# Row tiles 2 to 7 and weight halves in one queue, and a new order of the first stage's small work

## The diff under test

Row tiles 0 and 1 stay in SyncE's queue; 2 to 7 go to GpSimd's, in turns with the weight halves, and have semaphores of their own. The copy of transposed tile 2 goes from VectorE to ScalarE. TensorE does the first half of V(0) ahead of T(1). On ScalarE and VectorE the squares, means and copies stand ahead of gelus and statistics that they stood behind.

```diff
--- before.py
+++ after.py
@@ -190,8 +190,8 @@
             return [16] if j == 4 else [4 * j + i for i in range(4)]
 
 
-        HT_BY = {t: "hT_act" for t in (0, 4, 6, 8, 9, 10, 11, 16)}
-        HT_BY.update({t: "hT_dve" for t in (1, 2, 3, 5, 7, 12)})
+        HT_BY = {t: "hT_act" for t in (0, 2, 4, 6, 8, 9, 10, 11, 16)}
+        HT_BY.update({t: "hT_dve" for t in (1, 3, 5, 7, 12)})
         HT_BY.update({t: "hT_dma%d" % (t % 4) for t in (13, 14, 15)})
 
 
@@ -227,6 +227,10 @@
         MERGE = [(0, 0), (0, 1), (1, 0), (1, 1), (2, 0), (2, 1)] + [(m, si) for si in range(2, 5) for m in range(3)] + \
                 [(m, si) for m in range(3, 8) for si in range(5)]
         GATE_NO = {ms: 3 * i for i, ms in enumerate(MERGE)}
+
+        def x_by(t):
+
+            return "%s%d" % ("x_pool" if 2 <= t < 8 else "x_in", t % 4)
 
         def q_by(j):
 
@@ -594,8 +598,8 @@
             pe.wait_ge(*at("d_ident"))
             T(0)
             warm(3)
+            V(0, (0,))
             T(1)
-            V(0, (0,))
             V(1, (0,))
             T(2)
             V(0, (1,))
@@ -779,7 +783,7 @@
 
             def square(t):
 
-                act.wait_ge(*at("x_in%d" % (t % 4), t))
+                act.wait_ge(*at(x_by(t), t))
                 if t >= 4:
                     act.wait_ge(*at("mm_tr", t - 4))
                 up(fn(xnA[t % 4], xst[t % 4], AF.Square, accum_out=s_sq(t)), "sumsq", t)
@@ -911,18 +915,19 @@
             square(1)
             T(0)
             square(2)
+            T(2)
             square(3)
+            square(4)
             V(0)
             V(1)
-            square(4)
-            V(2)
             square(5)
             T(4)
+            V(2)
+            square(6)
             V(3)
-            square(6)
-            V(4)
             square(7)
             T(6)
+            V(4)
             V(5)
             V(6)
             V(7)
@@ -1286,24 +1291,23 @@
             T(1)
             mean(2)
             N(2)
-            T(2)
             mean(3)
             N(3)
+            mean(4)
             T(3)
-            mean(4)
             N(4)
-            V(0)
             mean(5)
             N(5)
-            V(1)
             T(5)
             mean(6)
+            V(0)
             N(6)
+            mean(7)
+            V(1)
+            N(7)
             V(2)
-            mean(7)
-            N(7)
+            T(7)
             V(3)
-            T(7)
             V(4)
             V(5)
             VF(0, 4)
@@ -1490,6 +1494,11 @@
             def load_half(nm, a):
                 dma(pool.dma_start(out=slots[slot_of[nm]][:, a * 2048:(a + 1) * 2048], in_=wpk[CH[nm]][:, a * 2048:(a + 1) * 2048]), *w_mark(nm, a))
 
+            def load_row(t):
+                if t >= 4:
+                    pool.wait_ge(*at("xn", t - 4))
+                dma(pool.dma_start(out=xst[t % 4], in_=xrow(t)), x_by(t), t)
+
             def rstd(t, n=1):
                 if t == 0:
                     pool.wait_ge(*at("const", "nhalf"))
@@ -1565,16 +1574,25 @@
                 up(tt(col(c + 2), col(c + 1), nhalf[:, 0:1], ALU.pow), "fin_rs", t)
 
             load_half("v", 0)
+            load_row(2)
             load_half("v", 1)
-            for t in range(6):
-                rstd(t)
-            pool.wait_ge(*at("x_in2", 6))
+            load_row(3)
+            rstd(0)
+            load_row(4)
+            rstd(1)
+            load_row(5)
+            rstd(2)
+            load_row(6)
+            rstd(3)
+            rstd(4)
+            load_row(7)
             load_half("pq", 0)
+            rstd(5)
             load_half("pq", 1)
             rstd(6)
             load_half("u", 0)
+            rstd(7)
             load_half("u", 1)
-            rstd(7)
             VF(0, 4)
             mask(0)
             rstd(8, 2)
@@ -1651,7 +1669,7 @@
             def load_row(t):
                 if t >= 4:
                     sp.wait_ge(*at("xn", t - 4))
-                dma(sp.dma_start(out=xst[t % 4], in_=xrow(t)), "x_in%d" % (t % 4), t)
+                dma(sp.dma_start(out=xst[t % 4], in_=xrow(t)), x_by(t), t)
 
             def load_wst(i):
                 dma(sp.dma_start(out=wsf[i], in_=wst[:, i * 512:(i + 1) * 512].rearrange("p (g i) -> p g i", g=4)), "d_wst%d" % i)
@@ -1663,7 +1681,7 @@
             def load_X(t):
                 dma(sp.dma_start(out=Xt(t), in_=xrow(t)), "X_in%d" % (t % 8), t)
 
-            for t in range(8):
+            for t in range(2):
                 load_row(t)
             sp.wait_ge(*at(*w_mark("pq", 0)))
             dma(sp.dma_start(out=bnd[:, B_CUR:B_SC], in_=cb[:, B_CUR:B_SC]), "d_bnd")
```

## The program it belongs to

```python
def decoder_layer(x, ...):
    h = rmsnorm(x, g_mix)                       # x * rsqrt(mean(x*x) + EPS) * g
    z = h @ w_in                                # 1024 -> 512 u, 512 v, 256 p, 256 q, 3 x 1024 gates
    u, v, p, q, gate_logits = jnp.split(z, cuts, axis=-1)
    u = jax.nn.gelu(u)
    vhat = layernorm(jax.nn.gelu(v), g_v, b_v)
    a = chunk_spatial_gate(u, vhat, w_s, b_s) @ w_out_a
    ...                                         # pooling b, cross-attention c
    x = x + (g_a * a + g_b * b + g_c * c) @ w_o
    h2 = rmsnorm(x, g_ffn)
    x = x + jnp.square(jax.nn.relu(h2 @ w_up)) @ w_down
```

## Baseline

| what | value |
|---|---|
| time, median of 3 runs | 933.86 us (933.74 to 934.05) |
| time of the profiled execution | 930.66 us |
| its span, slowest core (all cores 927.5 to 929.1) | 929.1 us |
| granted TensorE clock of the cores, mean | 0.996 to 0.998 |
| TensorE busy (PE) | 906.6 us, 98% |
| VectorE, ScalarE, GpSimd busy | 384.4, 305.0, 260.4 us |
| share of the chain that ended last: PE, DMA | 93%, 2% |
| in the first 75 us: transposes (L303) waiting for normalised rows | 8.9 us, 7 times, longest 1.9 us |
| median from issue to landing, first 30 us: a row tile, a weight half | 8.3 us, 11.5 us |
| issue of the first pq half | at 27.85 us |

### One profiled run, no edit

The page is one execution under the profiler, slowest core; times in us unless marked ns, Lnnn a source line. Parts: engine busy times, 40 slices in busy tenths (PEclk is TensorE's granted clock), DMA queues, the critical chain, the costliest instruction groups (busy, mean ns, idle before and its releaser), DMA issues.

```text
span 929.1 us, 15076 instructions; the slowest of 8 cores (927.5 to 929.1 us)
## 1 busy us (share of the span) xinstructions
PE 906.6 (98%) x5164; PEld 462.6 (50%) x5164; DVE 384.4 (41%) x640; ACT 305.0 (33%) x540; POOL 260.4 (28%) x281
## 2 busy tenths in 40 slices
PE   6899999999999999999999999999999999999996
PEld 2466554445555555544455444554445544455443
DVE  4667663243322232249532443124432234312576
ACT  3446847864222222223333001330013300133333
POOL 1224416233443333324333001330012310133112
PEclk9999999999999999999999999999999999999999
DMA  8785879023762221197730504105031050320133
GB/s 205 141 209 155 129 131 169 1 38 56 198 120 46 46 46 23 25 261 119 118 59 1 91 1 69 23 1 92 1 62 30 1 90 2 51 40 2 68 159 158
DMA packets 37942, 75.15 MB, mean 81 GB/s; under 512 B 23134, under 2 KB 24157, under 8 KB 34414
## 3 DMA queue, kind: packets, MB, share of 16 engines
q0 software_dynamic: 5904, 35.65, 23.7%
q1 hardware_dynamic: 31676, 38.25, 14.6%
q10 hardware_dynamic: 290, 0.30, 0.1%
HBM read 94.49 MB, written 10.22 MB: 113 GB/s over the span
## 4 chain that ended last, share of the span: by engine, by line
PE 93%; DMA 2%; DVE 1%; issue 1%; ACT 1%; POOL 0%; SPq 0%; POOLq 0%; DVEq 0%; ACTq 0%
PE bank L284 92%; DMA X<-x 2%; DVE X L1064 1%; PE bank L303 1%; DMA hT<-X 0%; ACT X L778 0%; ACT L778 0%; POOL stats L1482 0%; DVE stats L1096 0%; SPq L1654 0%; ACT fE L778 0%; DVE stats L1061 0%; POOLq L79 0%; DVE fA L1064 0%; DVE X L1056 0%
## 5 line engine op out<-in xcount | busy, mean ns | idle before, releaser
L284 PE MATMUL bank<-hT,slot 128*128 128x436 bf16 (+3 forms) x2480 | 466.5, 347 | 1.9 <-ACT X L778 1.0
L284 PEld LDWEIGHTS bank<-hT,slot 128*128 128x128 bf16 x2480 | 239.1, 98 | 214.2 <-issue 4.7
L284 PE MATMUL bank<-slot,CR 128*128 128x512 bf16 (+1 forms) x1384 | 296.3, 377 | 0.0
L778 ACT ACTIVATE fA<-bank 128x436 f32<-128x436 f32 (+2 forms) x207 | 110.7, 543 | 325.0 <-PE bank L284 298.9
L284 PEld LDWEIGHTS bank<-slot,CR 128*128 128x128 bf16 x1384 | 135.4, 98 | 159.8
L1064 DVE SCALAR_TENSOR_TENSOR X<-bank,stats,X 128x512 f32<-128x512 f32 (+1 forms) x137 | 102.2, 746 | 118.5 <-PE bank L284 118.5
L778 ACT ACTIVATE fW<-bank 128x436 f32<-128x436 f32 (+2 forms) x103 | 54.9, 535 | 165.8 <-PE bank L284 158.3
L1482 POOL TENSOR_TENSOR CR<-fA 128x436 bf16<-128x436 f32 (+1 forms) x69 | 67.5, 980 | 107.2 <-ACT fA L778 104.5
L1056 DVE TENSOR_TENSOR CR<-fA 128x436 bf16<-128x436 f32 (+1 forms) x51 | 32.8, 646 | 115.8 <-ACT fA L778 115.8
L1056 DVE TENSOR_TENSOR fA<-bank,fA 128x436 f32<-128x436 f32 (+1 forms) x77 | 42.8, 603 | 83.4 <-PE bank L284 83.3
L778 ACT ACTIVATE CC<-X 128x1024 bf16<-128x1024 f32 (+2 forms) x36 | 36.3, 1009 | 81.5 <-DVE X L1056 42.3
(11 more groups left out here) (110 smaller groups left out, 471.1 us busy)
## 6 DMA issues: line engine op xcount, KB each, us to landing
slot<-wpk POOLq DMA_DIRECT2D x27, 1024.0 KB, 12.9
X<-x SPq DMA_DIRECT2D x34, 512.0 KB, 9.8
y<-hT SPq DMA_DIRECT2D x16, 512.0 KB, 2.6
slot<-wpk POOLq DMA_DIRECT2D x6, 512.0 KB, 11.6
CR<-ck POOLq DMA_DIRECT2D x4, 512.0 KB, 10.4
CR<-cv POOLq DMA_DIRECT2D x4, 512.0 KB, 12.8
CR<-mem SPq DMA_DIRECT2D x2, 512.0 KB, 6.6
gb<-gvec SPq DMA_DIRECT2D x2, 512.0 KB, 11.6
```

Of the source, the lines that this page charges most:

```text
L284: return pe.matmul(out, lhsT=lhsT, rhs=rhs, start=first, stop=last)
L778: return act.activation(out=out, in_=in_, func=func, **kw)
```

## Expected

The prediction took the first 37 us, where TensorE waits for row 3 and VectorE's normalisations, as the bound: 5.4 us saved less 0.9 us gives 929.4 us, range 926.8 to 932.2, with a 0.86 chance of faster.

## Timing with the edit

About level: a run takes 0.4% less time than it did.

The changed kernel took 929.63 us, the median of 6 runs (929.19 to 931.04), beside 933.95 us for the kernel before, the median of its 6 runs in the same comparison. Two of those six (1106.66 and 1114.41 us) fell in a slow state of the chip, so from here on only fast runs are compared: the four fast ones have a median of 933.80 us. The ratio is 0.996, with a 95% interval of 0.9945 to 0.9974, so 2.4 to 5.1 us less. The changed kernel is faster, by about 0.4%.

The account below looks back on a forecast made before the run.

Parts of the forecast that it names:

- The place: First 37 us: TensorE waits there, is fully busy from 40 us on, so what the start gains should reach the end.
- Normalisations closer together, 3.6 us by four steps of 3.5 that become 2.6: VectorE, tiles 3 to 7: earlier means hide rstd and statistics move behind normalisations; four steps save 3.6 us.
- Row 3 landing 1.5 to 2 us earlier through the new queue: Row tile 3's load: four rows and two halves ahead instead of five rows, so it lands 1.5 to 2 us earlier.
- the further copy on ScalarE: ScalarE gets one more copy of 1 us, named within the 0.9 us taken off for gaps.
- Weight half pq leaving near 21 us instead of 27.85: Weight half pq goes out after row 7, near 21 us instead of 27.85, so later transfers shift along.
- The way to the other side: GpSimd's queue: rstd behind waiting row loads; if row 7 takes 11 us, v stage ends 1 to 2 us later, 935.5 us.
- The total: Start of the kernel: 5.4 us saved together, less 0.9 us for gaps, predicting 929.4 us.
- 0.9 us for gaps: Deduction for gaps that reordering opens elsewhere: ScalarE's further copy of 1 us and statistics coming later into the P stage.

Follow-up runs that it names:

- the base: The kernel before with its 20 transposing DMAs replaced by plain ones of the same bytes; mean span of the cores 929.13 us, ratio 1.0005.

## Looking back

### Why the prediction was right on the time, and where its sum was not

The main cause of the measured outcome is the new order of the small work on VectorE and ScalarE: tiles 3 to 7 are normalised in 11.6 us instead of 14.0 (mean of the cores). To tell the parts of the change apart, kernels were run whose transposing DMAs, all behind the first 75 us, were replaced by plain ones. In these the mean span of the eight cores was 929.13 us for the kernel before and 926.76 us for the full change. With the new order and the old row queue, and tile 1's transposition kept ahead of the first v product, it was 926.84 us. The new queue alone gave 928.87 us, which is the kernel before within its uncertainty of 0.4 us.

What the order does is seen on a core that met no slow v product between these tiles (core 1, with transposing DMAs):

| normalisations | before | after | what stands between them |
|---|---|---|---|
| tile 3 to 4 | 3.7 us | 2.8 us | tile 4's mean no longer waits behind tile 3's copy; the 0.8 us of waiting for rstd are gone |
| 4 to 5 | 3.0 us | 2.1 us | a v statistic has moved away; the wait for rstd stays (0.81 us) |
| 5 to 6 | 4.1 us | 3.7 us | the wait for rstd (1.2 us) is gone; VectorE now waits 0.87 us for tile 5's transposition |
| 6 to 7 | 3.1 us | 2.6 us | the wait for rstd is filled with the v statistic |

How much comes from the earlier means and how much from the later statistics was not run apart.

**The place.** It was said that TensorE waits in the first 37 us, is fully busy afterwards, and that what the start gains reaches the end. Right: behind tile 7's transposition each core needed 891.7 to 892.5 us before and 891.8 to 892.4 us after.

**Normalisations closer together, 3.6 us by four steps of 3.5 that become 2.6.** The mechanism is right and carries the result; the size was too large: the four steps took 2.9 us each, a saving of 2.4 us. Two readings in it were off. It put a v statistic and a hidden wait into every step, but the first step never held a statistic, and tile 5 still waits for rstd, as its mean stands right ahead of its normalisation. And it counted VectorE's own work alone, while its order also waits for what TensorE delivers: tile 5's copy stands ahead of tile 6's mean, and tile 5's transposition behind a v product. Without a slow product the steps sum to 11.2 us, 0.8 us over the forecast. On three of the eight cores one such product (8 matrix products) took 3.1 to 3.4 us in place of 1.89, after TensorE had idled 2.9 us or more, and there they sum to 12.2 or 12.3 us; on the slowest core it was 3.11 us, in a window of 7 us with a granted clock of 0.76.

**Row 3 landing 1.5 to 2 us earlier through the new queue.** This step failed. With the queue alone the square of tile 3 started 0.4 us earlier, and tile 7 no earlier at all. In the changed kernel tile 3's square started later than before, by 0.8 us, and by 0.5 us with plain DMAs: the change puts the copy of tile 2 ahead of that square, and on no core was the row still awaited when the copy ended. The Trainium skill states in "PSUM — Partial Sum Buffer", section "Engine vs sequencer instructions", that the queues of ScalarE, VectorE and GpSimd are strictly first in, first out. The traces agree: with the new order and the old queue ScalarE idled 5.63 us on one core until tile 2 was transposed, and tile 3's square started only behind that copy. Putting that one copy back on VectorE took another 1.1 us off the mean span (925.70 against 926.76 us). The prediction did name the further copy on ScalarE, but priced it by its duration and not by what it holds back. The second thing ahead of tile 3 was not named at all: the first half of tile 0's v product ahead of tile 1's transposition. With the old queue it cost 1.0 us, as this product could start only at 13.4 us, when its weights had landed; with the new queue it starts at 12.1 us. The queue takes 1.1 us off the new order (927.84 to 926.76 us), so most of what it does in this change seems to be that, though the new queue without this swap was not run.

**Weight half pq leaving near 21 us instead of 27.85.** It left at 24.1 us in the mean of the cores (27.5 before), as it stands behind row 7, which waits until tile 3 is normalised. The direction is right, and nothing shows that the time depended on it.

**The way to the other side.** It was feared that rstd behind row loads in GpSimd's queue, and a row 7 that takes 11 us to land, would cost more than was gained. The first half of it exists: VectorE waited 1.77 us for tile 1's rstd instead of 0.8. The second does not: on the slowest core row 7 was issued at 23.6 us and landed in 5.1 us, and nothing waited for it.

**The total.** 5.4 us less 0.9 us for gaps made 929.4 us, and 929.63 us was measured. Part of that agreement is luck. In the two profiled executions tile 3's normalisation came 0.7 us later instead of 1.5 to 2 us earlier and the four steps gave 2.4 us instead of 3.6, so tile 7's transposition came 1.7 us earlier, not 4.5. Over all runs the mean span of the cores fell by 2.7 us (929.03 to 926.29); where the 1 us between these two figures lies, no trace shows. The median of the slowest core fell by 4.2 us in the same comparison, but that figure also depends on which core meets a late stall: against 40 further runs of the kernel before (medians 932.8 and 932.9 us) the same 929.63 us is 3.2 us less.

### What to carry to other kernels

Where short steps pass a tile from engine to engine, price a moved instruction by what stands behind it in that engine's order, not by its own duration: a 1 us copy that waits for another engine held back a square whose data were there, and a product that waited for weights held back the transposition of a tile that was ready. Put work whose input is surely there first, and fill a known wait (here 0.8 us for GpSimd's power) with the previous tile's copy. And when the metric is the slowest of eight cores, look at the mean of the cores too before a gain of 0.2 to 0.5% is sized.

### What the runs showed of the hardware

Two plain facts were not expected. First, the same idle time of TensorE does not always have the same price. In the changed kernel's execution TensorE idled 2.94 us ahead of tile 3's transposition on cores 3, 4 and 5 alike. The 8 products behind it took 1.89 us on core 3, where the granted clock stayed at 1.00, but 3.11 us on core 4 and 3.39 us on core 5. These are two windows of core 4, and one of core 5:

```profile
25.00:26.50 1.50, 1.50 (x6) 0.58 (x5) 0.70 (x2) 0.00 (x0) 0.65 (x2) 0.50 0.03 5
27.30:29.30 2.00, 2.00 (x15) 1.02 (x13) 0.49 (x1) 1.76 (x3) 0.00 (x0) 0.97 1.14 301
```

```profile
23.00:25.00 2.00, 2.00 (x6) 0.73 (x5) 1.27 (x3) 0.00 (x0) 0.88 (x3) 0.50 0.83 268
```

A clock of 0.50 is the lower of the two levels, 1.2 GHz, and 1.00 the upper, 2.4 GHz. Each of the eight profiled executions has such a product of 2.9 to 3.6 us in its first stage on at least three of its cores, and the cores differ from execution to execution. In the changed kernel it cost time where VectorE waited for a transposition behind it: on cores 4, 5 and 6 tiles 3 to 7 took 12.2 or 12.3 us. Cores 1, 2 and 7 met one ahead of tile 3's transposition and took 11.2 us, as the two cores without one did.

Second, a core can lose some 3 us far from the change. In the profiled execution of the base, core 5 took 931.8 us and the others 926.9 to 929.3. Its window of 100 to 120 us, and that of core 1 of the same execution:

```profile
100.00:120.00 20.00, 17.60 (x108) 8.85 (x107) 11.51 (x21) 14.32 (x26) 8.69 (x9) 0.92 0.69 139
```

```profile
100.00:120.00 20.00, 18.75 (x127) 9.63 (x126) 12.45 (x23) 14.36 (x26) 8.69 (x9) 1.00 0.69 141
```

Core 5 has a clock of 0.92 and less done. What it waited for, by the list of TensorE's waits of that window:

```profile
PE bank L284 <- DMA hT<-X: 2.1, 1, 2.1
PE bank L284 <- ACT CR L778: 0.2, 1, 0.2
```

A P product waits there 2.1 us for rows in hT that a DMA writes (tiles 13 to 15 come that way); on core 1 the same wait is 0.9 us. The same stretch had a clock of 0.91 on the slowest core of the change with plain DMAs, of the queue alone and of the copy put back, so it belongs to no one order or queue. In the profiled executions of the original two kernels, with transposing DMAs, and in two of the six others it was 1.00 on all cores, so whether the plain DMAs have a part in it is open. But losses of this size are there without them too: in 25 runs of the kernel before 11% of the cores lay over 2 us above the median of their own run. A core like this may be why the profiled execution of before (930.66 us) lay 3 us under its timed median; that was not shown, as the timed runs have no trace.
